# Down-projection weights of the experts issued from ScalarE's queue beside SyncE's

## What was changed

SyncE no longer issues units 16 to 23. ScalarE does, on its own DMA queue: before it waits for the values of the first sigmoid of a pair it waits for the buffers of units 16 to 19 and issues them, and ahead of the second it does so for units 20 to 23. The conditions on `s_used` are the same as before. Bytes, buffers and products are unchanged.

```diff
                     with sp.Fori(0, PAIRS - 1) as i:
-                        for u in range(RING, PER):
+                        for u in range(RING, 2 * KT):
                             sp.wait_ge(s_used, (p * PAIRS + i) * PER + (u + 1))
                             load_expert_unit(sp, A, S, i, u)
                         for u in range(RING):
                             sp.wait_ge(s_used, (p * PAIRS + i) * PER + (PER + u + 1))
                             load_expert_unit(sp, A, S, i + 1, u)
-                    for u in range(RING, PER):
+                    for u in range(RING, 2 * KT):
                         sp.wait_ge(s_used, p * (PAIRS * PER) + ((PAIRS - 1) * PER + u + 1))
                         load_expert_unit(sp, A, S, PAIRS - 1, u)
...
-                def gates(it):
+                def gates(it, pair):
                     for j in range(2):
+                        for u in range(2 * KT + 4 * j, 2 * KT + 4 * j + 4):
+                            act.wait_ge(s_used, it * PER + (u + 1))
+                            load_expert_unit(act, A, S, pair, u)
                         act.wait_ge(s_glu, it * 2 + (j + 1))
                         act.activation(sig, glu, ACT.Sigmoid, scale=ALPHA).then_inc(s_sig, 1)
...
                     take(first)
-                    gates(first)
+                    gates(first, 0)
                     with act.Fori(0, PAIRS - 1) as i:
                         it = p * PAIRS + i
                         middle(it, True)
-                        gates(it + 1)
+                        gates(it + 1, i + 1)
                     middle(first + (PAIRS - 1), False)
```

## The program it belongs to

```python
def expert_block(args):
    tok, p, e = args
    xb = h_pad[tok]
    gu = xb @ w_gu[e] + b_gu[e]                    # w_gu[e]: 1024 x 2048
    glu = jnp.minimum(gu[:, :D_EXPERT], SWIGLU_LIMIT)
    lin = jnp.clip(gu[:, D_EXPERT:], -SWIGLU_LIMIT, SWIGLU_LIMIT)
    act = glu * jax.nn.sigmoid(SWIGLU_ALPHA * glu) * (lin + 1.0)
    return (act @ w_down[e] + b_down[e]) * p[:, None].astype(h.dtype)   # w_down[e]: 1024 x 1024
```

## Baseline

| what | value |
|---|---|
| time, median of 3 runs | 2121.72 us (2120.38 to 2124.76) |
| the profiled execution's own time | 2120.16 us |
| its span | 2118.1 us |
| TensorE (PE) busy | 1920.5 us, 91% |
| ScalarE (ACT) busy | 435.6 us, 21% |
| VectorE (DVE) busy | 614.9 us, 29% |
| moved by DMA | 566.73 MB, 268 GB/s over the span |
| units of `w_gu` | 256 issues of 1024 KB |
| units of `w_down` | 128 issues of 1024 KB |

### Profiler output for the unedited kernel

One profiled execution on the slowest core, in us unless ns is written; L12 is line 12 of the kernel. 1 busy time (PEld: TensorE's weight loads), 2 busy tenths in 40 slices (PEclk: granted clock), 3 DMA queues, 4 the chain that ended last, 5 costly groups with the idle time before them and its releaser, 6 DMA issues. The chain is left out here.

```text
span 2118.1 us, 24891 instructions
## 1 busy us (share of the span) xinstructions
PE 1920.5 (91%) x9336; PEld 1037.7 (49%) x9336; DVE 614.9 (29%) x1347; ACT 435.6 (21%) x870; POOL 66.9 (3%) x86
## 2 busy tenths in 40 slices
PE   6999996999999789999999888989998889999997
PEld 3346454978878443323333333233333244767775
DVE  1476464438320311101111111111111122532223
ACT  3222731346311121001111110111111022521011
POOL 1000500100000000000000000000000000000000
PEclk9999997899999999999999999999999999999999
DMA  8443347134544579999999999999999971214442
GB/s 357 159 172 139 143 113 152 61 113 139 191 162 156 238 289 416 419 419 419 416 418 416 418 416 419 419 420 417 417 417 417 397 262 68 96 50 149 153 158 105
DMA packets 140187, 566.73 MB, mean 268 GB/s; under 512 B 35904, under 2 KB 43840, under 8 KB 100736
## 3 DMA queue, kind: packets, MB, share of 16 engines
q1 hardware_dynamic: 140128, 565.92, 68.7%
HBM read 555.26 MB, written 10.62 MB: 267 GB/s over the span
## 5 line engine op out<-in xcount | busy, mean ns | idle before, releaser
L2026 PE MATMUL expert_gb<-expert_ring,hT 128*64 128x512 f32 x1024 | 270.5, 607 | 69.8 <-DMA expert_ring<-in_w_gu 68.2
L2026 PE MATMUL expert_lb<-expert_ring,hT 128*64 128x512 f32 x1024 | 262.8, 592 | 0.0
L1931 DVE TENSOR_SCALAR hT<-expert_gb 128x512 f32<-128x512 f32 x32 | 22.1, 692 | 717.7 <-PE expert_lb L2026 717.7
L2074 PE MATMUL expert_yb<-expert_ring,hT 128*64 128x512 f32 x512 | 222.7, 592 | 1.5 <-DMA expert_ring<-in_w_down 1.5
L2074 PE MATMUL expert_yb<-expert_ring,h2T 128*64 128x512 f32 x512 | 222.8, 592 | 0.0
L2026 PEld LDWEIGHTS expert_gb<-expert_ring,hT 128*64 128x64 f32 x1024 | 59.3, 135 | 250.5 <-DMA expert_ring<-in_w_gu 201.1
L467 PE MATMUL mix_in_pj<-hT,mix_in_pj_ring 128*128 128x512 f32 (+1 forms) x384 | 144.5, 536 | 1.3 <-DVE hT L587 1.3
L2026 PEld LDWEIGHTS expert_lb<-expert_ring,hT 128*64 128x64 f32 x1024 | 72.8, 137 | 147.0 <-issue 147.0
L2424 PE MATMUL attend_bank<-hT,expert_ring 128*128 128x256 f32 x640 | 141.4, 379 | 0.0
L2074 PEld LDWEIGHTS expert_yb<-expert_ring,hT 128*64 128x64 f32 x512 | 69.9, 137 | 143.3 <-issue 140.4
L2424 PEld LDWEIGHTS attend_bank<-hT,expert_ring 128*128 128x128 f32 x640 | 121.6, 190 | 25.1 <-issue 9.6
(11 more groups left out here) (468 smaller groups left out, 2266.1 us busy)
## 6 DMA issues: line engine op xcount, KB each, us to landing
expert_ring<-in_w_gu SPq DMA_DIRECT2D x256, 1024.0 KB, 19.7
expert_ring<-in_w_down SPq DMA_DIRECT2D x128, 1024.0 KB, 20.7
fill_w<-in_w_fill SPq DMA_DIRECT2D x48, 512.0 KB, 3.8
mix_in_wm<-in_w_mod_units SPq DMA_DIRECT2D x11, 2048.0 KB, 9.0
expert_ring<-in_w_up_units SPq DMA_DIRECT2D x22, 1024.0 KB, 5.5
mix_in_pj_ring<-in_w_in_units SPq DMA_DIRECT2D x12, 1024.0 KB, 4.8
expert_ring<-in_w_down SPq DMA_DIRECT2D x22, 512.0 KB, 3.4
expert_ring<-in_w_in SPq DMA_DIRECT2D x4, 2048.0 KB, 11.7
```

The lines of the kernel that those rows point to most:

```text
L1931: v.tensor_scalar(glu, gb[j][:], LIMIT, None, ALU.min).then_inc(s_glu, 1)
L2026: m = pe.matmul(b[halves[h], :], xT[:, k, x], ring[:, z, c0 + 512 * h:c0 + 512 * h + 512], start=False, stop=(k == KT - 1))
L2074: m = pe.matmul(yb[h][halves[j], :], hidT[j][:, c, hh * SLOTS:(hh + 1) * SLOTS], ring[:, z, a * F + 512 * h:a * F + 512 * h + 512], start= ...
```

## Timing with the edit

The kernel now needs 0.74% more time.

The changed kernel takes 2138.4 us (median of 6 runs, 2132.1 to 2144.6), the kernel before 2122.2 us (6 runs): a ratio of 1.0074 with a 95% interval of 1.0055 to 1.0094, about 16 us slower. That is under 1%, but the interval leaves out 1. The profiled execution took 2135.2 us, with a span of 2132.3 us against 2118.1.

What follows compares the result with a forecast made beforehand. The prediction took the weight stream (DMA engines at 418 GB/s) to bound the expert stage. It summed 2121.7 + 12.5 (tail) + 4 (gaps), rounded down for an imperfect share, to 2136 us, range 2118 to 2185.

Steps and rivals of the forecast that it cites:

- Bound by the stream, no byte removed, ScalarE's issues free: Expert stage: DMA engines busy throughout at 418 GB/s, 60 us a pair; bytes and products unchanged; issuing costs idle ScalarE nothing that counts.
- The share of the two queues: Expert stage: engines share evenly, so about five down units land before the last gate-up unit, which comes 12.5 us late.
- Gaps in the middle: Middle of the expert stage: about one unit outstanding at the first release, 0 to 1 us a pair, estimate 4 us over 16.
- The tail: Last pair: the shift of the last gate-up unit is exposed, so TensorE's remaining some 22 us start 12.5 us later.
- The sum: Whole kernel: 2121.7 + 12.5 + 4, rounded down for an imperfect share, 2136 us; slower had chance 0.68.
- The rival with the uneven share: Expert stage: share favours gate-up packets, down units stall TensorE, ring dry about 5 us a pair, 2200 us; no own chance.
- The way to the other side: Expert stage: two queues keep engines fuller where 4 KB rows run at 410 GB/s, up to 8 us, 2114; faster 0.14.

## Review

### Why the prediction was right in its sum and wrong in its terms

The main cause of the measured 16 us (ratio 1.0074): with a second queue the weight units no longer land in the order in which TensorE uses them. The 12 slots of the ring fill with units that have landed and can't be used yet, once in two pairs TensorE stands still for 8.9 to 9.5 us for down units that are late, its granted clock falls to 0.50 in that wait, and so it releases their slots 1.4 to 3.0 us later than at full clock. By then the stream has nothing left to transfer. Seven such gaps of 0.8 to 2.5 us, once in two pairs, sum to 13.6 us; the weight stream, which bounds this stage, ends 13.0 us later (1705.0 against 1692.0), and the stage 15.9 us later.

**Bound by the stream, no byte removed, ScalarE's issues free.** Right. The stream ran at 418 GB/s before, over stretches of 120 us, and in the changed kernel at 408 to 428 in windows of 5 us between 1080 and 1125 us, but for the one with the gap. ScalarE's usual issue took 0.38 us in idle time (the longest 6.5 us, in a pair whose sigmoid then still waited for VectorE), and in the whole stage VectorE waited once for a sigmoid, for 0.4 us.

**The share of the two queues.** Wrong, and it is the step that failed: the prediction assumed "that the engines share evenly". While both queues had work (1098 to 1111 us) they were served 485 and 488 entries (an entry is a row of a unit, or one of a few small transfers), which is 3.58 MB of 8 KB gate-up rows against 1.87 MB of 4 KB down rows. The prediction had the gate-up units (those of `w_gu`) come late; it was the down units (of `w_down`): landing 22.5 us after their issue against 11.3 us for gate-up, with 74.6 us of waits for down units and 19.8 us for gate-up. With down rows of 8 KB the same two queues moved 3.20 and 3.15 MB, and all waits (77.2 us) moved to the gate-up units. The Trainium skill ("DMA: Bandwidth & Descriptors", section on queues, rings and completion order) says that a DMA engine takes turns between queues at the granularity of a packet of some 9 to 17 descriptors. That the engines take turns agrees with the trace; but a unit is 8 entries of 8 KB or 16 of 4 KB for each of 16 engines, so turns of a whole unit would have given 50 to 50, and 66 to 34 in bytes was measured. The measurement decides here: the turns went by equal numbers of entries.

**Gaps in the middle: 4 us predicted.** Mis-sized: the gaps sum to 13.6 us, and the stream ends 13.0 us later. The prediction counted the units still outstanding when TensorE makes its first release, which is the right thing to count, but it did so for an even share only and had no long wait of TensorE and no lower clock in it. The loss is also not a steady one: pairs alternate between 68.7 and 54.0 us. In the long one TensorE stands still for 9.5 us ahead of the last two down units, then runs at a granted clock of 0.50 (1.2 GHz), so that its last step, the products of these two units, takes 6.2 us in place of 3.4, and the gap follows. That the gap hangs on the lower clock is seen in single steps. Each of the seven gaps is shorter than what the lower clock added to the step ahead of it (17.5 us in sum against 13.6). With seven extra products in the wait some of these steps stayed at full clock: in five executions of kernels with 4 KB rows, over 8 us lay between this step and the one before it in 28 pairs; 25 at the lower clock all left a gap, and three at full clock left none. Over the whole kernel this gave no clear difference (2139.9 us against 2144.4 for the same unrolled loop without extra products, intervals overlapping), as the clock fell in many pairs all the same; what a clock kept up throughout would give back stays open. A late release makes a gap at full clock too: with 16 extra products, 14.0 us of them, in the wait, the gaps grew to 31.4 us in sum and the time to 2162.6.

**The tail: 12.5 us predicted.** Mis-sized in this kernel: 2.9 us more than before lie between the stream's end and the stage's, since TensorE comes to the last pair with its gate-up units in the ring and waits for nothing in it. The mechanism is real where TensorE is caught up with the stream: with the down units of the last pair alone on ScalarE's queue the stream ended as before, gate-up units came 3.8 us apart instead of 2.5, the stage ended 9.2 us later, and the kernel took 2131.7 us, 10.4 more than before. With the down units of all pairs but the last on that queue it took 2134.4 us, and the last pair was no shorter than in the changed kernel (48.7 and 48.6 us), so the two losses don't add.

**The sum.** 12.5 and 4 us were forecast, 2.9 and 13.0 came: 16.5 and 15.9, a right sum by two errors that cancel. The rival with the uneven share, put at 5 us a pair and 2200 us, named the right waits (TensorE stalled by down units, the ring then dry), without the clock in them, and had over five times the size: 13.6 us of gaps over 15 pairs is 0.9 us a pair. Only every second pair has a gap, and that one is 2 us or so. The way to the other side, queues that keep the engines fuller, did not show: with both queues at work they moved 419 GB/s (418 over a stretch of the stage before), and with rows of 8 KB two queues took 2128.5 us where one took 2112.5.

**Would an even share have saved it?** No. With rows of one size and an even share two queues took 16.1 us more than one (medians). In the profiled executions the stage ended 18.4 us later, 10.4 us of it at the stream's end and 8.0 behind it. The prediction had reckoned with just this share and put 4 and 12.5 us there, so both terms were mis-sized even where its assumption held. Loss came with both shares that were run; two queues that keep the order of use were not tried.

### What to carry to other kernels

When a stage is bound by its weight stream and one queue already keeps it full, look first at what a second queue can add. Here it added no bandwidth (419 against 418 GB/s) and only changed the order of landing. With a ring of few slots, keep the transfers in the order of use, and before splitting them over queues ask which units will be in the ring, landed and useless, when the consumer next releases a slot. A wait of the consumer is harmless while the stream runs, but look at the granted clock when it ends: here it doubled the time of the next products, and their late release was what stopped the stream. Read the loss from the stream's own rate in short windows, and look there for what released it late.

### What the runs showed of the hardware that was not expected

- Two queues with work share by entries and not by bytes: 485 to 488 entries with 8 KB and 4 KB rows (66 to 34 in bytes), 439 to 432 with 8 KB rows in both (50 to 50 in bytes).
- Longer rows gave more than two queues did: with 8 KB rows for the down units alone, on one queue, the kernel took 2112.5 us, 9 us less than before (ratio 0.9951, 0.9934 to 0.9968), and stretches of 120 us ran at 422 GB/s in place of 418.
- An issue on ScalarE's queue took 0.38 us as a rule and up to 6.5 us, in pairs in which the four issues of a group took 13.9 to 16.0 us in place of 5.5.
- TensorE's clock fell to 0.50 not only in the one wait of 9.5 us: with both queues on 8 KB rows it fell from 1.00 to 0.50 around 1078 us, after products that alternated with waits of 1.2 and 3.0 us, and four products then took 1.98 us in place of 1.08.
- Unrolling TensorE's loop over the pairs by two, with no other edit, went with 2144.4 us against 2138.4. The expert stage was no longer for it (it ended at 1712.1 us against 1713.55); the time behind the stage was, with 424.4 us against 418.8. Why was not followed.
